# Closing of the first MLP: column halves in turn instead of depth halves

**Profile.** How to read it: one execution, slowest core, us unless ns; L and a number is a source line. 1 busy time by engine, 2 the same in 40 slices (tenths; PEclk the granted TensorE clock), 3 DMA queues, 4 the chain that set the end, 5 groups by cost and what they waited for, 6 DMA issues and landing times. The chain is left out here.

```text
span 1516.2 us, 18690 instructions
## 1 busy us (share of the span) xinstructions
PE 1476.6 (97%) x7613; PEld 1202.8 (79%) x7613; DVE 809.3 (53%) x1131; ACT 565.4 (37%) x874; POOL 301.9 (20%) x299
## 2 busy tenths in 40 slices
PE   7999999999999999999999999999999999999998
PEld 5888788886788888888887776777788888888886
DVE  4231434578657537434355699869656434233425
ACT  4231534457635413223143532384534223112212
POOL 1000100000021897000002289733510000000000
PEclk9999999999999999999999999999999999999999
DMA  5231222220032323232332222210013222222322
GB/s 188 97 98 64 80 84 78 77 84 1 29 132 79 110 84 112 83 111 84 111 111 66 85 83 85 63 56 29 29 56 124 99 93 102 89 105 87 108 73 81
DMA packets 38858, 129.25 MB, mean 85 GB/s; under 512 B 4676, under 2 KB 23004, under 8 KB 27380
## 3 DMA queue, kind: packets, MB, share of 16 engines
q1 hardware_dynamic: 38484, 127.93, 24.7%
q10 hardware_dynamic: 288, 0.12, 0.0%
HBM read 124.82 MB, written 3.17 MB: 84 GB/s over the span
## 5 line engine op out<-in xcount | busy, mean ns | idle before, releaser
L266 PE MATMUL bank<-xT_hi,ring_hi 128*128 128x512 f32 (+2 forms) x928 | 355.2, 383 | 6.5 <-DVE xT_lo L1780 4.3
L266 PE MATMUL bank<-xT_lo,ring_hi 128*128 128x512 f32 (+2 forms) x928 | 351.9, 379 | 0.0
L266 PE MATMUL bank<-xT_hi,ring_lo 128*128 128x512 f32 (+2 forms) x928 | 351.7, 379 | 0.0
L247 DVE TENSOR_TENSOR ring_lo<-ring_raw,ring_hi 128x2048 fp32r<-128x2048 f32 (+3 forms) x112 | 256.6, 2293 | 167.9 <-ACT ring_hi L233 167.8
L233 ACT CAST ring_hi<-ring_raw 128x2048 fp32r<-128x2048 f32 (+4 forms) x114 | 211.0, 1852 | 241.2 <-DMA ring_raw<-in_w_ff 130.8
L266 PEld LDWEIGHTS bank<-xT_hi,ring_hi 128*128 128x128 f32 (+1 forms) x928 | 174.1, 188 | 47.6 <-issue 9.4
L266 PEld LDWEIGHTS bank<-xT_hi,ring_lo 128*128 128x128 f32 (+1 forms) x928 | 174.1, 188 | 33.7
L266 PEld LDWEIGHTS bank<-xT_lo,ring_hi 128*128 128x128 f32 (+1 forms) x928 | 174.1, 188 | 32.6
L266 PE MATMUL bank<-ring_hi,hid_hi 128*128 128x512 f32 x416 | 162.0, 389 | 0.0
L266 PE MATMUL bank<-ring_hi,hid_lo 128*128 128x512 f32 x416 | 161.8, 389 | 0.0
L266 PE MATMUL bank<-ring_lo,hid_hi 128*128 128x512 f32 x416 | 161.8, 389 | 0.0
(11 more groups left out here) (505 smaller groups left out, 2131.3 us busy)
## 6 DMA issues: line engine op xcount, KB each, us to landing
ring_raw<-in_w_ff SPq DMA_DIRECT2D x30, 1024.0 KB, 4.8
ring_raw<-in_w_up SPq DMA_DIRECT2D x22, 1024.0 KB, 4.8
ring_raw<-in_w_proj SPq DMA_DIRECT2D x8, 1024.0 KB, 4.9
ring_raw<-in_w_gates SPq DMA_DIRECT2D x8, 1024.0 KB, 4.8
ring_raw<-in_w_fm SPq DMA_DIRECT2D x12, 512.0 KB, 4.8
ring_raw<-in_w_dn_a SPq DMA_DIRECT2D x6, 1024.0 KB, 4.8
ring_raw<-in_w_proj SPq DMA_DIRECT2D x8, 512.0 KB, 4.6
ring_raw<-in_w_out SPq DMA_DIRECT2D x4, 1024.0 KB, 4.8
```

The costliest lines, as they stand in the source:

```text
L247: k.nc.vector.tensor_tensor(k.ring.lo[:, g % SLOTS, 0:n], k.raw[:, g % SLOTS, 0:n], plain(k.ring.hi[:, g % SLOTS, 0:n]), ALU.subtract).the ...
L266: mm = k.nc.tensor.matmul(out, x, y, start=first and n == 0, stop=last and n == 3 * len(pairs) - 1)
```

**Starting point.**

| | us |
|---|---|
| median of 3 runs | 1521.76 (1520.78 to 1522.93) |
| profiled execution | 1517.99 |
| its span | 1516.2 |
| TensorE busy | 1476.6 (97%) |
| VectorE busy | 809.3 (53%) |
| ScalarE busy | 565.4 (37%) |
| GpSimd busy | 301.9 (20%) |

**Reference program.**

```python
def rms_norm(x, g):
    xf = x.astype(jnp.float32)
    y = xf * lax.rsqrt(jnp.mean(xf * xf, axis=-1, keepdims=True) + EPS)
    return (y * g.astype(jnp.float32)).astype(x.dtype)
...
        hn = rms_norm(h, norm_mlp_pre)
        ff = jnp.square(jax.nn.relu(hn @ w_ff1)) @ w_ff2
        h = h + rms_norm(ff, norm_mlp_post)
```

**Change tried.** A subclass of the closing is used for the first MLP. TensorE sums both phases of the first column half for all four tiles, then for each tile both phases of the second half, with the transposes of tiles 0 and 1 between the two phases of tiles 2 and 3. VectorE adds the first halves to `y` as they get ready and scales them by the gain in place, ScalarE squares them; the second halves are taken tile by tile. The order in which the four chunks of w_ff2 are loaded is changed to match. Casts and subtractions of weight chunks get other places in ScalarE's and VectorE's order: the fourth chunk of the closing behind the first halves, the next stage's first chunk behind tile 0's second half. The squares' unused output goes to the tile's bank instead of a scratch tile, and the buffers are placed anew.

```diff
--- before.py
+++ after.py
@@ -1831,6 +1831,181 @@
                 s.base += n
 
 
+class HalvesClosing(Closing):
+
+
+    def note_freed(self):
+        k = self.k
+        for n in (0, 2):
+            k.w_used.base += 1
+            k.freed[self.first + n] = (k.w_used.sem, k.w_used.base)
+        k.freed[self.first + 1] = (self.done.sem, self.done.base + T)
+        k.freed[self.first + 3] = (self.done.sem, self.done.base + 2 * T)
+
+    def order(self, t, c):
+
+        return t + 1 if c == 0 else T + t + 1
+
+    def pe(self, pe, held=None):
+        k, nc = self.k, self.k.nc
+
+        def product(p, t, c):
+            g = self.first + 2 * c + p
+            pairs = [(self.lhs(f, t), slot(k, g, i * 512, i * 512 + 512)) for i, f in enumerate(self.phases[p])]
+            return products(k, self.bank(t, c)[:, :], pairs, p == 0, p == 1)
+
...
+        for p in range(2):
+            wait_chunk(k, pe, self.first + p)
+            pe.wait_ge(*self.needs[p, 0])
+            for t in range(T):
+                if p == 0:
+                    pe.wait_ge(*held[2 * t])
+                mm = product(p, t, 0)
+                if p:
+                    mm.then_inc(self.done.sem, 1)
+                elif t == T - 1:
+                    mm.then_inc(k.w_used.sem, 1)
+        for t in range(T):
+            pe.wait_ge(*held[2 * t + 1])
+            if t == 0:
+                wait_chunk(k, pe, self.first + 2)
+            mm = product(0, t, 1)
+            if t == T - 1:
+                mm.then_inc(k.w_used.sem, 1)
+            if t >= 2:
+                turn(t - 2)
+            if t == 0:
+                wait_chunk(k, pe, self.first + 3)
+            product(1, t, 1).then_inc(self.done.sem, 1)
+        half = S // 2
+        wait_chunk(k, pe, self.end)
+        pe.wait_ge(self.low.sem, self.low.base + 4)
+        for n in range(2):
+            if n < len(self.ahead):
+                self.begin(n, 0, half)
+            turn(2 + n)
+        for r in range(2):
+
+            pe.wait_ge(self.low.sem, self.low.base + 7 + r)
+            for n in range(len(self.ahead)):
+                mm = self.begin(n, half, S, 4 * r, 4 * r + 4)
+                if r:
+                    mm.then_inc(self.ahead_done.sem, 1)
+
+    def square_part(self, act, t, c):
+        x = 2 * t + c
+        act.wait_ge(self.taken.sem, self.taken.base + self.order(t, c))
+        self.k.nc.scalar.activation(self.bank(t, c)[:, :], self.part[:, t, self.cols(c)], ACT.Square, scale=1.0 / 32,
+                                    accum_out=self.ms[:, x:x + 1]).then_inc(self.sq_y.sem, 1)
+
+    def square_sum(self, act, t):
+        for c in range(2):
+            x = 8 + 2 * t + c
+            act.wait_ge(self.added.sem, self.added.base + 2 * t + c + 1)
+            act.wait_ge(self.sq_y.sem, self.sq_y.base + T + t + 1)
+            self.k.nc.scalar.activation(self.bank(t, c)[:, :], self.k.h[:, t, self.cols(c)], ACT.Square, scale=1.0 / 32,
+                                        accum_out=self.ms[:, x:x + 1]).then_inc(self.sq_h.sem, 1)
+
+    def act(self, act):
+        k = self.k
+        for g in range(self.first, self.first + 3):
+            split_hi(k, act, g + 1)
+        for t in range(T):
+            self.square_part(act, t, 0)
+        split_hi(k, act, self.end)
+        for t in range(T):
+            self.square_part(act, t, 1)
+            if t == 0:
+                split_hi(k, act, self.end + 1)
+            if t:
+                self.normalise(act, t - 1)
+            self.square_sum(act, t)
+            if t:
+                self.high_part(act, t - 1)
+        self.high_part(act, 3)
+        split_hi(k, act, self.end + 2)
+
+    def dve(self, dve):
+        k, v = self.k, self.k.nc.vector
+
+        def take(t, c):
+            dve.wait_ge(self.done.sem, self.done.base + self.order(t, c))
+            y = self.part[:, t, self.cols(c)]
+            v.tensor_tensor(y, y, self.bank(t, c)[:, :], ALU.add).then_inc(self.taken.sem, 1)
+
+        def scale(t, c):
+
+            dve.wait_ge(self.sq_y.sem, self.sq_y.base + self.order(t, c))
+            y = self.part[:, t, self.cols(c)]
+            v.tensor_tensor(y, y, self.gain[:, self.cols(c)], ALU.mult).then_inc(self.scaled.sem, 1)
+
+        def mean(a, x):
+
+            v.tensor_scalar(self.ms[:, 16 + x:17 + x], self.ms[:, a:a + 1], self.ms[:, a + 1:a + 2], EPS, ALU.add,
+                            ALU.add).then_inc(self.mean.sem, 1)
+
+        def add(t):
+            dve.wait_ge(self.root.sem, self.root.base + 2 * t + 1)
+            for c in range(2):
+                h = k.h[:, t, self.cols(c)]
+                dve.wait_ge(self.scaled.sem, self.scaled.base + self.order(t, c))
+                v.scalar_tensor_tensor(out=h, in0=self.part[:, t, self.cols(c)], scalar=self.rs[:, t:t + 1], in1=h, op0=ALU.mult,
+                                       op1=ALU.add).then_inc(self.added.sem, 1)
+
+        def last_norm():
+            t = T - 1
+            dve.wait_ge(self.root.sem, self.root.base + 2 * t + 2)
+            dve.wait_ge(self.turned.sem, self.turned.base + 2 * (t - 1))
+            for c in range(2):
+                v.scalar_tensor_tensor(out=self.xn[:, t % 2, self.cols(c)], in0=k.h[:, t, self.cols(c)],
+                                       scalar=self.rs[:, T + t:T + t + 1], in1=self.gain2[:, self.cols(c)],
+                                       op0=ALU.mult, op1=ALU.mult).then_inc(self.xs.sem, 1)
+
...
+        Chain(dve, k.sig("dve_chain"))(v.memset(self.half, -0.5))
+        for g in range(self.first, self.first + 3):
+            split_lo(k, dve, g + 1)
+        dve.wait_ge(self.g_in.sem, self.g_in.base + 32)
+        for t in range(T):
+            take(t, 0)
+            if t:
+                scale(t - 1, 0)
+        scale(T - 1, 0)
+        split_lo(k, dve, self.end)
+        for t in range(T):
+            take(t, 1)
+            dve.wait_ge(self.sq_y.sem, self.sq_y.base + T + t + 1)
+            mean(2 * t, t)
+            scale(t, 1)
+            if t == 0:
+                split_lo(k, dve, self.end + 1)
+            add(t)
+            dve.wait_ge(self.sq_h.sem, self.sq_h.base + 2 * t + 2)
+            mean(8 + 2 * t, T + t)
+            if t == T - 1:
+                last_norm()
+            if t:
+                low_part(t - 1)
+        low_part(T - 1)
+        split_lo(k, dve, self.end + 2)
+
+
 def stage_closing(k, closing):
 
     closing.note_freed()
@@ -2140,8 +2315,8 @@
     up = [i for i, x in enumerate(tile) if x[0] == "up"]
     taken = k.sig("gemm_free_dve").base
     begun2, _, _ = gemm(k, g + 4, KD, 8, feature_tiles(k.xT, (0, P), 2 * P), 0, range(4))
-    closing = Closing(k, "mlp1", g, lambda f, t: hid[:, f, t * P:(t + 1) * P], FULL_DEPTH, "norm_mlp_post",
-                      (152, 120, 124, 156, 104), pre=1, part=y, ahead=(begun2, k.sig("proj2_done")),
+    closing = HalvesClosing(k, "mlp1", g, lambda f, t: hid[:, f, t * P:(t + 1) * P], FULL_DEPTH, "norm_mlp_post",
+                      (152, 152, 152, 156, 166), pre=1, part=y, ahead=(begun2, k.sig("proj2_done")),
                       needs={(0, 0): (k.sig("gemm_free_dve").sem, taken + up[-5] + 1),
                              (1, 0): (k.sig("gemm_free_dve").sem, taken + up[-1] + 1)})
 
@@ -3730,8 +3905,7 @@
                 add_weights(k, *columns_of(d, "w_ff1", (0, 1), 4, 512, 256 * half, 256 * half + 256))
         whole("w_ff1", range(4 * q + (2 if q == 0 else 0), 4 * q + 4))
         first = 8 * (q // 2) + 2 * (q % 2)
-        at = (0, 1, 4, 5) if q < MLP1_PARTS - 1 else (0, 4, 1, 5)
-        whole("w_ff2", [first + i for i in at])
+        whole("w_ff2", [first + i for i in (0, 1, 4, 5)])
 
     for name, pair, a, b in PROJ2_FEATURES:
         add_weights(k, *columns_of(d, name, pair, 4, 512 if name == "w_fm" else 352, a, b))
```

More of the change, by code:

```diff
@@ L1831, in close, with turn, low_part @@
                 s.base += n
+class HalvesClosing(Closing):
[14 more added lines that the diff above has]
+            return products(k, self.bank(t, c)[:, :], pairs, p == 0, p == 1)
+        def turn(t):
+            for f in range(KD):
+                if f % 4 == 0:
+                    pe.wait_ge(self.xs.sem, self.xs.base + 2 * t + f // 4 + 1)
+                mm = nc.tensor.transpose(self.bank(t, f // 4)[:, f % 4 * P:f % 4 * P + P],
+                                         self.xn[:, t % 2, f * P:(f + 1) * P], k.ident[:, :])
+                if f % 4 == 3:
+                    mm.then_inc(self.turned.sem, 1)
+        for p in range(2):
[92 more added lines that the diff above has]
+                                       op0=ALU.mult, op1=ALU.mult).then_inc(self.xs.sem, 1)
+        def low_part(t):
+            for c in range(2):
+                dve.wait_ge(self.high.sem, self.high.base + 2 * t + c + 1)
+                hi = plain(k.xT.hi[:, 4 * c:4 * c + 4, t * P:(t + 1) * P])
+                v.tensor_tensor(k.xT.lo[:, 4 * c:4 * c + 4, t * P:(t + 1) * P],
```

(4 more changed lines are left out.)

**Outcome.** Run time stayed within half a per cent, up by 0.27%.

| | before | after |
|---|---|---|
| median of 18 runs each, us | 1520.76 (1517.34 to 1523.61) | 1525.01 (1523.29 to 1528.61) |
| ratio | 1 | 1.0027, 95% interval 1.0021 to 1.0033 |
| profiled execution, us | 1517.99 | 1524.45 |
| its span, us | 1516.2 | 1522.7 |
| mean granted clock in it | 0.997 | 0.994 |

The changed kernel is 4.2 us (0.27%) slower. The two profiled executions lie further apart (6.5 us) than the medians, so the spans are compared stretch by stretch. The closing is measured from its first product (786.30 before, 788.18 after) to the first full product of the next stage (851.36 before, 855.89 after).

What follows compares the result with a forecast made beforehand. TensorE was taken to bound the kernel, losing time only where it waits for other engines; 3.3 + 1.9 - 1.6 - 0.5 = +3.1 us gave 1524.9 us, between 1522.9 and 1526.7, slower 0.53.

Steps and rivals of the forecast that it cites:

- the late low part of the closing's fourth weight chunk: In the closing, TensorE wants this chunk at 810.8 but its subtraction ends near 814.0: a new wait, +3.3 us.
- the whole chain behind: After the late chunk: tile 0's second half added at 817.0, not 813.70; products at 845.01 start near 848.1; following stage moves along.
- Tile 0's transposes: In the closing, they come near 828.5 with TensorE there at 824.9: wait of 3.6 us instead of 1.66, +1.9 us.
- the way to "not slower": Shorter tile chains: both later waits vanish, 3.3 us against 3.4 going, 1521.7 us; faster 0.05, within 0.2% 0.42.
- Tile 1's transposes: In the closing, TensorE's wait of 1.80 us before them shrinks to 0.2, -1.6 us.
- the tail: Behind the closing's last half: the same chain, to give back some 0.5 us.

**Why the prediction came out as it did.**

**The main cause: the late low part of the closing's fourth weight chunk.** The prediction read from the new order that ScalarE squares all four first halves before it casts this chunk, and that TensorE would want it after one product. The changed kernel's timeline shows the cast at 811.50, the subtraction done at 815.71 and TensorE waiting 2.94 us; 3.3 us had been forecast (the prediction's own times, 814.0 and 810.8, make 3.2). With the cast and subtraction alone put back ahead of the first halves, and all else as changed, the kernel took 1.0002 of the time before (0.9992 to 1.0011) where the change takes 1.0027 (1.0021 to 1.0033). So this one placement carries the measured loss, and what is left of the change neither gains nor loses anything that could be measured.

**Nothing behind it absorbs the wait.** The forecast let the whole chain behind move along. It did: in the kernel before, with only that low part made late, a wait of 3.1 us was added to all the others, none of which shrank, and the time was 1.0038 of the kernel before (1.0025 to 1.0050).

**Tile 0's transposes.** Forecast was a wait of 3.6 us in place of 1.66, because VectorE subtracts the next stage's first chunk ahead of tile 0's sum with h. Measured: 3.02 us, so +1.4 us and not +1.9. That is also why the way to "not slower" did not open: it needed tile 0 to wait as before. The chain was read rightly up to here, but moving that subtraction behind the sum, in the changed kernel, did not free the wait: it went from 3.02 to 2.06 us, still before tile 0's transposes, and the time did not fall (1.0037, 1.0023 to 1.0051). There the subtraction ran at the same time as GpSimd's work for tile 0; GpSimd's root took 2.60 us where the same operation takes 0.55 to 1.00 in the kernel before, and ScalarE, idle for 4.36 us, had to wait for it. These 1.6 to 2.05 us more are about the wait that was left.

**Tile 1's transposes and the tail.** A wait of 1.80 us was to shrink to 0.2; it vanished. The terms of the waits in the trace are 2.94 + 1.36 - 1.80 = +2.5 us, and the closing is 2.7 us longer, against a forecast of 3.1.

**The steps that failed, and the luck in the number.** The tail behind the last half was to give back 0.5 us. It gives back nothing: its waits are 1.6 us in both kernels, and from tile 1's transposes to the last products it takes 13.15 us before and 13.14 after. Tile 0's term was 0.5 us too large, which cancels that. The sum had 3.1 us, while the medians of 18 runs each lie 4.2 us apart; the forecast time of 1524.9 us came so near 1525.01 us because it was added to a median of 1521.76, while the kernel before is at 1520.76 over more runs. What lies between 2.7 and 4.2 us is not in the closing's waits. The prediction had no term for TensorE's granted clock, and the whole runs point there: the changed kernel's 18 runs had a mean granted clock of 0.9943, 15 runs of the kernel before 0.9959. Among those 15 runs alone, a clock lower by 0.001 goes with 0.95 us more (a line fitted to them; seven other runs of that kernel give 1.66), so the clock's part is some 1.6 to 2.7 us by this estimate. It can't be set against the 4.2 us exactly: these 15 runs have a median of 1519.8 us, 5.2 us under the changed kernel, and the seven others have a clock of 0.9950.

**What a wait can do to the clock.** Twelve added waits of 2.6 us in dense products were each followed by a fall of the clock to 0.50, the lower of its two levels (1.2 GHz of 2.4), and cost 4.5 us each, 1.7 of them for the clock (20.5 / 12). Twelve of 1.5 us cost 1.8 us each, and none was followed by a fall. The closing's waits are 1.66 and 1.80 us in the kernel before, and 2.94 and 3.02 in the changed one. That such falls make the changed kernel's lower clock is not shown: in its profiled execution neither of these two waits was followed by one, and its falls stand elsewhere. For a link to the late chunk speaks that the kernel before with only the late low part had 0.9944 over 5 runs, and the changed kernel with that part put back 0.9954 over 11. Putting it back took 3.8 us off, more than the 2.9 us of its wait, though the interval would also allow 2.9.

What the Trainium skill says of this stands in TensorE: Matmul & The Clock Gate, section "What's actually happening": the low clock is the default state, activity lifts it, and there are two levels and none between. The runs agree: in the changed kernel with the next stage's subtraction moved, the clock was 0.50 from 815 to 821 us, behind the 2.94 us wait, and 1.00 again from 824 to 827; averages between belong to stretches that span a change. The same section says that the monitor runs freely and that the point where the clock changes varies between runs. It fits that waits of one length were followed by a fall in one trace and not in another: neither of the changed kernel's two long waits was, while with the fourth chunk's cast and subtraction put back the one of 3.02 us was (0.67 and 0.76 in the 6 us behind it).

**Still open.** The three traces with the longest closings (67.7 us and more) also show two falls in the following stages, near 935 and 1051 us, that the traces of the kernel before and of the changed kernel with the fourth chunk put back lack; those stages took 1.6 to 2.0 us longer from the closing to the end. A longer closing is not needed for them: both traces with added waits in the second block, whose first closing is as before (65.0 and 65.1 us), show the same two falls ahead of these waits, near 932 and 1050 us:

```profile
930.00:936.00 6.00, 6.00 (x19) 3.13 (x20) 5.16 (x6) 0.22 (x1) 5.92 (x4) 0.72 0.00 0
1047.00:1053.00 6.00, 6.00 (x50) 4.45 (x50) 6.00 (x10) 2.78 (x5) 4.39 (x4) 0.72 0.01 3
```

(These are stretches of the run with the short waits; the third number from the end, 0.72, is the granted clock.) The clock ahead of the closing fell near 178 us in the traces of all four kernels with an altered closing and in the one with the long waits, whose closing is unaltered, and not in those of the kernel before and of the short waits. The code is the same there, so the 1.9 us by which the changed kernel's closing starts later are none of the change's doing. What sets these falls off, and whether the late chunk makes them likelier, stays open.

**What to carry to other kernels.**

When a cast or a subtraction of weights moves in an engine's order, work out for each chunk when its last part is ready and when TensorE wants it; operations that wait for products (here the squares of four halves) in front of it make the weights as late as those products. Price a new wait of TensorE by its length and, where it is as long as those seen here, in the middle of dense products, by the clock that may fall behind it: one wait of 2.6 us cost 4.5 us here, while one of 1.5 us cost 1.8 us. When work of VectorE moves to another place, look at what GpSimd does at that time: here each slowed the other, and a wait of 3.0 us that was to go shrank by only 1.0 us.

**What the runs showed of the hardware.**

- Waits of 2.48 to 2.58 us were followed by the low clock twelve times in twelve, waits of 1.40 to 1.50 us never in twelve, among products that kept TensorE busy otherwise. The Trainium skill (TensorE: Matmul & The Clock Gate, section "HAM oscillation — how this bites in real kernels") tells of a kernel that waited for a DMA at each step of its depth and started each step at the low clock; here a plain semaphore wait on GpSimd did it.
- In the closings the same length was no rule: of four kernels with a wait of 2.9 to 3.1 us, the traces of two show a fall right behind one, and those of two show none. In one of them a wait of 2.06 us was followed by a fall as well. The waits of 1.66 and 1.80 us were followed by none in any of four traces.
- Operations of VectorE and GpSimd that ran at the same time each took longer. The subtraction of a 128x2048 chunk took 2.29 us with GpSimd idle (after the change), 4.11 us in the kernel before, where a 128x1024 multiplication on GpSimd overlapped it by 1.97 us, and 3.70 us where the next chunk's subtraction had been moved and such a multiplication overlapped it by 1.55 us. There it was GpSimd's 128x1 root that started during the subtraction: it overlapped it by 2.19 us and took 2.60 us, where the eight roots of the kernel before took 0.55 to 1.00. Both subtractions took longer by their overlap less some 0.15 us (1.82 and 1.41), and the root by 1.6 to 2.05: what started later took longer by nearly the whole overlap. The rows of the kernel before and of the changed one:

```profile
823.55 2.40 POOL L1717 TENSOR_TENSOR cl_xn_mlp<-h,cl_gain_mlp 128x1024 f32<-128x1024 f32 x1 [1.53 <-DVE h L1763]
823.98 4.11 DVE L247 TENSOR_TENSOR ring_lo<-ring_raw,ring_hi 128x2048 fp32r<-128x2048 f32 x1
```

```profile
822.10 2.29 DVE L247 TENSOR_TENSOR ring_lo<-ring_raw,ring_hi 128x2048 fp32r<-128x2048 f32 x1 [0.98 <-ACT ring_hi L233]
```

- ScalarE's squares took 0.60 us each with the unused output in a bank, and 0.61 to 0.64 us with it in a scratch tile.
